# A causal convolution as matmuls: four phases to eight, tap blocks by transfer, and a new order of the first loads

### What is the reference?

```python
h = _rmsnorm(x, g_mix)
proj = h @ w_in                      # 1024 -> 4*1024 + 2*1024 + 1024 + 3*1024 columns
...
a, gt = jnp.split(glu_in, 2, axis=-1)
u = a * jax.nn.sigmoid(gt)
ext = jnp.concatenate([conv_buf.astype(u.dtype), u], axis=1)
y = lax.conv_general_dilated(ext, conv_w[:, None, :].astype(u.dtype), (1,), 'VALID',
                             dimension_numbers=('NWC', 'WIO', 'NWC'),
                             feature_group_count=D_CONV) + conv_b    # width 31, one filter per channel
y = _standardize(y) * ln_g.astype(jnp.float32) + ln_b.astype(jnp.float32)
y = jax.nn.silu(y).astype(glu_in.dtype) @ w_conv_out
```

### What was edited?

- Eight phases of 16 channels take the place of four phases of 32. There are 64 groups with five matmuls each, over 128 columns, in place of 32 groups with nine over 256.
- GpSimd no longer builds `Ab`. It zeroes the two buffers once a turn and casts the taps to a scratch tensor in DRAM; the queue of SyncE places them, four transfers per channel block, each 32 partitions by 8 groups by 320 bytes, on the block diagonal. The matmul reads its stationary matrix with a stride of five elements.
- The host orders the tokens of x by phase within each 128, so that `u` and `z` move with one transfer per channel block where there were four on one side.
- The conv state of the samples is ordered by the host as well, and is turned with 64 + 64 transposes in place of 128 + 128; the new token is put in place by VectorE.
- The first weight blocks come in three column pieces each, and the first turn begins with half (0, 0) after four row blocks, then (1, 0), (0, 1), (1, 1), with the other rows' transposes between.
- VectorE sums the convolution in one operation over four groups in place of two operations over one group each.

```diff
--- before.py
+++ after.py
-PH = 4
-NG = 32
-MT = 9
+PH = 8
+CG = 16
+NG = 64
+MT = 5
+HL = MT - 1
+GS = 8
+CB = 4
+TW = GS * CB * PH * MT
...
-    Ab = [tile("Ab%d" % i, [4, MT, 128], BF16, at=r_at + 9216 * i) for i in range(2)]
-    up = [tile("up%d" % i, [4, 8 + NP], BF16, at=r_at + 18432 + 2112 * i) for i in range(3)]
-    uc = [tile("uc%d" % i, [PH, NP], BF16, at=r_at + 24768 + 2048 * i) for i in range(2)]
+    Abf = [tile("Ab%d" % i, [128 * GS * MT], BF16, at=r_at + 10240 * i) for i in range(2)]
+    Ab = [t.rearrange("p (g j m) -> p g j m", g=GS, m=MT) for t in Abf]
+    up = [tile("up%d" % i, [GS, HL + NP], BF16, at=r_at + 20480 + 2112 * i) for i in range(3)]
+    uc = [tile("uc%d" % i, [PH, NP], BF16, at=at) for i, at in enumerate((r_at + 26816, sbfs1_at))]
...
-                for gi in range(8):
-                    g = 8 * q + gi
-                    for r in range(PH):
-                        ins = pe.transpose(PSB[b][32 * r:32 * r + 32, C(gi)], X9[:, r, 32 * g:32 * g + 32], ident_b)
+                for gi in range(16):
+                    ins = pe.transpose(PSB[b][:, 64 * gi:64 * gi + 64], X9[0:64, 16 * q + gi, :], ident_b[0:64, 0:64])
                 ins.then_inc(mm.s, mm.hit(*key))
             key = ("s", "X1")
             b, s, v = bank(key, a_out, *key)
             if v:
                 pe.wait_ge(s, v)
-            pe.wait_ge(x1ld.s, x1ld.at("all"))
+            pe.wait_ge(x1g.s, x1g.at("all"))
             for g in range(NG):
-                for r in range(PH):
-                    ins = pe.transpose(PSB[b][32 * r:32 * r + 32, g * SB:(g + 1) * SB], X1[0:SB, r, 32 * g:32 * g + 32],
-                                       ident_b[0:SB, 0:SB])
+                ins = pe.transpose(PSB[b][:, g * SB:(g + 1) * SB], X9[64:64 + SB, g, :], ident_b[64:64 + SB, 64:64 + SB])
...
+            if cc == 4:
+                pe.wait_ge(d_out.s, d_out.at("s", "y", 0))
+            for gi in range(GS):
                 for m in range(MT):
-                    pe.matmul(PS[CT][:, g * SB:(g + 1) * SB], Ab[cc % 2][:, gi, m, :],
-                              ext[:, g, m * SB:(m + 1) * SB] if m < 8 else extn[:, g, :], start=m == 0, stop=m == MT - 1)
+                    g = GS * cc + gi
+                    pe.matmul(PS[CT][:, g % 32 * SB:(g % 32 + 1) * SB], Ab[cc % 2][:, gi, :, m],
+                              ext[:, g, m * SB:(m + 1) * SB] if m < HL else extn[:, g, :], start=m == 0, stop=m == MT - 1)
...
+            def glu_half(cc, hf):
+                j, m = cc // 4, cc % 4
+                for name, free in (("ga", d_out), ("gg", a_out)):
+                    blk = P + (name, j)
+                    w = wblock(blk)
+                    if WI[blk] < 2:
+                        part = wfirst[name][min(m, 2)]
+                        pe.wait_ge(part.s, part.at("all"))
+                    if cc == 0 and name == "ga":
+                        pe.wait_ge(a_norm.s, a_norm.at(P + ("h", 4 * hf + 3), "T"))
+                    key = P + (name, cc, hf)
+                    b, s, v = bank(key, free, *key)
+                    if v:
+                        pe.wait_ge(s, v)
+                    group8(PS[b], lambda kc: w[:, kc, C(m)], lambda kc: actT[:, kc, H(hf)]).then_inc(mm.s, mm.hit(*key))
+                    last_of[blk] = key
+
             def glu(cc):
-                j, m = cc // 4, cc % 4
                 for hf in range(2):
-                    for name, free in (("ga", d_out), ("gg", a_out)):
-                        blk = P + (name, j)
-                        w = wblock(blk)
-                        if cc == 0 and name == "ga":
-                            pe.wait_ge(a_norm.s, a_norm.at(P + ("h", 4 * hf + 3), "T"))
-                        key = P + (name, cc, hf)
-                        b, s, v = bank(key, free, *key)
-                        if v:
-                            pe.wait_ge(s, v)
-                        group8(PS[b], lambda kc: w[:, kc, C(m)], lambda kc: actT[:, kc, H(hf)]).then_inc(mm.s, mm.hit(*key))
-                        last_of[blk] = key
+                    glu_half(cc, hf)
 
             def conv(cc):
                 a, us_ = Ab[cc % 2], up[(8 * u + cc) % 3]
-                pe.wait_ge(p_tap.s, p_tap.at(*P, "A", cc))
+                pe.wait_ge(tapld[cc % 2].s, tapld[cc % 2].at(u, cc))
...
-                    for gi in range(2):
+                    for gi in range(4):
                         for m in range(MT):
-                            ins = pe.matmul(PS[b][:, gi * NP:(gi + 1) * NP], a[:, 2 * gp + gi, m, :],
-                                            us_[:, 2 * gp + gi, m:m + NP], start=m == 0, stop=m == MT - 1)
+                            ins = pe.matmul(PS[b][:, gi * NP:(gi + 1) * NP], a[:, 4 * gp + gi, :, m],
+                                            us_[:, 4 * gp + gi, m:m + NP], start=m == 0, stop=m == MT - 1)
                     ins.then_inc(mm.s, mm.hit(*key))
...
-            if u == 0:
-                for c in range(NC):
-                    norm_T(P + ("h", c))
...
-            glu(0)
-            glu(1)
+            if u:
+                glu(0)
+                glu(1)
+            else:
+                for c in range(4):
+                    norm_T(P + ("h", c))
+                glu_half(0, 0)
+                for c in (4, 5):
+                    norm_T(P + ("h", c))
+                glu_half(1, 0)
+                for c in (6, 7):
+                    norm_T(P + ("h", c))
+                glu_half(0, 1)
+                glu_half(1, 1)
             for cc in range(8):
                 if cc + 2 < 8:
...
-            gate(0)
-            gate(1)
             if u:
+                gate(0)
+                gate(1)
                 halo_in(0)
+            else:
+                gate_half(0, 0)
+                for c in (6, 7):
+                    turned(P + ("h", c), actT)
+                gate_half(1, 0)
+                gate_half(0, 1)
+                for c in range(2):
+                    square_x(("mem", c))
+                act.wait_ge(xsld.s, xsld.at("h"))
+                s_square(("s", "h"), xts0, hs0, 32)
+                gate_half(1, 1)
             for cc in range(8):
...
+            def gated_half(cc, hf):
+                n = 8 * u + cc
+                key = P + ("ga", cc, hf)
+                dve.wait_ge(mm.s, mm.at(*key))
+                dve.wait_ge(a_out.s, a_out.at(*P, "gg", cc, hf))
+                if hf == 0 and n >= 2:
+                    dve.wait_ge(ust[n % 2].s, ust[n % 2].at((n - 2) // 8, (n - 2) % 8))
+                t = tar(P + ("gg", cc, hf))
+                if last and hf:
+                    dve.tensor_tensor(tail[:, cc, :].rearrange("p (n r) -> p r n", r=PH),
+                                      PS[BANK[key]][:, 384:512].rearrange("p (r n) -> p r n", r=PH)[:, :, 12:16],
+                                      t[:, 384:512].rearrange("p (r n) -> p r n", r=PH)[:, :, 12:16], ALU.mult)
+                dve.tensor_tensor(uc[cc % 2][:, :, hf * 64:(hf + 1) * 64].rearrange("p r (k n) -> p k r n", n=CG),
+                                  PS[BANK[key]].rearrange("p (k r n) -> p k r n", r=PH, n=CG),
+                                  t.rearrange("p (k r n) -> p k r n", r=PH, n=CG), ALU.mult).then_inc(
+                    d_out.s, d_out.hit(*key))
...
-                    for gi in range(2):
-                        bias = cvp[:, 0, 4 * cc + 2 * gp + gi:4 * cc + 2 * gp + gi + 1]
-                        if (cc, gp) == (0, 0):
-                            ins = dve.tensor_scalar(accS[:, gi, :], ps[:, gi * NP:(gi + 1) * NP], bias, None, ALU.add)
-                        else:
-                            if gi == 0:
-                                dve.wait_ge(d_out.s, d_out.at(*P, "accS", *((cc, 0) if gp else (cc - 1, 1))))
-                            ins = dve.scalar_tensor_tensor(accS[:, gi, :], ps[:, gi * NP:(gi + 1) * NP], bias, accS[:, gi, :],
-                                                           ALU.add, ALU.add)
+                    if (cc, gp) == (0, 0):
+                        dve.wait_ge(d_norm.s, d_norm.at("bias sums"))
+                        ins = dve.tensor_tensor(accS, ps.rearrange("p (a b) -> p a b", a=4),
+                                                sml[:, 44:48].unsqueeze(2).broadcast_to([128, 4, NP]), ALU.add)
+                    else:
+                        dve.wait_ge(d_out.s, d_out.at(*P, "accS", *((cc, 0) if gp else (cc - 1, 1))))
+                        ins = dve.tensor_tensor(flat(accS), ps, flat(accS), ALU.add)
...
+            def new_token_by_group(r):
+                if r == 0:
+                    dve.wait_ge(x1ld.s, x1ld.at("all"))
+                    dve.wait_ge(x1z.s, x1z.at("zeros"))
+                dve.tensor_copy(X9[64:64 + SB].rearrange("p g (c r) -> p g c r", r=PH)[:, :, :, r],
+                                X1n[96:96 + SB, r, :].rearrange("p (g c) -> p g c", c=CG)).then_inc(x1g.s, x1g.hit("all"))
...
+        def first_blocks():
+
```

(133 more changed lines are left out.)

201 lines of the change are left out of this document (105 added, 96 removed).

### What did one profiled run look like?

How to read it: one execution, slowest core, us unless ns; L and a number is a source line. 1 busy time by engine, 2 the same in 40 slices (tenths; PEclk the granted TensorE clock), 3 DMA queues, 4 the chain that set the end, 5 groups by cost and what they waited for, 6 DMA issues and landing times.

```text
span 1564.9 us, 29435 instructions; the slowest of 8 cores (1557.2 to 1564.9 us)
## 1 busy us (share of the span) xinstructions
PE 1461.1 (93%) x9718; PEld 765.1 (49%) x9718; DVE 816.6 (52%) x1474; ACT 640.3 (41%) x1134; POOL 566.5 (36%) x570
## 2 busy tenths in 40 slices
PE   2899999999999989999889799899999999999997
PEld 1456445454644544444444565454555455444443
DVE  2357676565653544444455357764665245434345
ACT  4222557463745454243443113676646124302102
POOL 2666566352254220111126466565515431000002
PEclk9899999999999999999999899999999999999999
DMA  9665795677689999998878465725457285745523
GB/s 232 131 117 106 119 194 84 135 148 152 151 160 218 219 187 182 165 174 155 161 140 186 118 110 81 134 56 71 55 95 116 49 142 76 99 65 70 75 34 115
DMA packets 170937, 198.63 MB, mean 127 GB/s; under 512 B 7918, under 2 KB 152558, under 8 KB 170618
## 3 DMA queue, kind: packets, MB, share of 16 engines
q0 software_dynamic: 92544, 106.31, 49.1%
q1 hardware_dynamic: 78250, 90.45, 20.1%
HBM read 265.68 MB, written 39.31 MB: 195 GB/s over the span
## 4 chain that ended last, share of the span: by engine, by line
PE 81%; issue 4%; DVE 4%; ACT 4%; DMA 4%; POOL 3%; DVEq 0%; ACTq 0%; POOLq 0%; SPq 0%
PE ps L496 67%; PE ps L778 4%; DMA wtab<-taps 2%; DMA xin<-xp 1%; PE ps L599 1%; POOL Ab L2255 1%; PE ps L611 1%; PE ps L1027 1%; PE ps L1002 1%; DVE td L1751 1%; PE ps L887 1%; PE ps L907 1%; PE ps L916 1%; POOL qT L2289 1%; PE ps L507 1%
## 5 line engine op out<-in xcount | busy, mean ns | idle before, releaser
L496 PE MATMUL ps<-actT,wbuf 128*128 128x512 bf16 x2304 | 518.7, 383 | 14.5 <-DMA wbuf<-w_in 6.8
L496 PEld LDWEIGHTS ps<-actT,wbuf 128*128 128x128 bf16 x2304 | 223.4, 99 | 280.4 <-issue 30.8
L496 PE MATMUL ps<-wbuf,actT 128*128 128x512 bf16 x1536 | 355.0, 381 | 4.0 <-ACT zTs L1521 1.4
L496 PE MATMUL ps<-wbuf,rT 128*128 128x512 bf16 x1024 | 230.7, 383 | 0.1
L496 PEld LDWEIGHTS ps<-wbuf,actT 128*128 128x128 bf16 x1536 | 146.4, 98 | 168.7 <-issue 12.6
L2124 DVE SCALAR_TENSOR_TENSOR rT<-ps,ta 128x512 bf16<-128x512 f32 x128 | 88.2, 691 | 143.0 <-ACT ta L1561 143.0
L1561 ACT ACTIVATE ta<-ps 128x512 f32<-128x512 f32 x128 | 76.3, 597 | 205.7 <-PE ps L496 204.0
L496 PEld LDWEIGHTS ps<-wbuf,rT 128*128 128x128 bf16 x1024 | 98.6, 99 | 118.2 <-issue 7.5
L2255 POOL TENSOR_TENSOR Ab<-wtab,chant 128x1152 bf16<-128x1152 bf16 x64 | 133.4, 2118 | 57.5 <-PE ps L778 44.0
L2144 DVE TENSOR_TENSOR merged<-ps,merged 128x512 f32<-128x512 f32 x128 | 88.0, 690 | 109.2 <-PE ps L496 108.2
L1751 DVE TENSOR_TENSOR td<-ps,cs 128x512 f32<-128x512 f32 x128 | 79.7, 683 | 31.3 <-PE ps L496 17.7
(11 more groups left out here) (252 smaller groups left out, 2008.1 us busy)
## 6 DMA issues: line engine op xcount, KB each, us to landing
wbuf<-w_in POOLq DMA_DIRECT2D x40, 1024.0 KB, 14.1
S32s<-sret SPq DMA_DIRECT2D x32, 512.0 KB, 9.5
srs<-S32s SPq DMA_DIRECT2D x32, 512.0 KB, 9.3
wbuf<-w_up POOLq DMA_DIRECT2D x16, 1024.0 KB, 16.7
wbuf<-w_dn POOLq DMA_DIRECT2D x16, 1024.0 KB, 12.4
Kb<-ck POOLq DMA_DIRECT2D x16, 512.0 KB, 14.5
Vb<-cv POOLq DMA_DIRECT2D x16, 512.0 KB, 12.8
yp<-merged SPq DMA_DIRECT2D x16, 512.0 KB, 2.7
```

The source lines that it names most:

```text
L496: ins = pe.matmul(out, lhsT(kc), rhs(kc), start=kc == 0, stop=kc == 7)
```

### What were the times without the change?

| what | value |
|---|---|
| median of 3 runs | 1569.8 us (1566.84 to 1570.32) |
| span of the profiled execution | 1564.9 us on the slowest core |
| spans of the eight cores | 1557.2 to 1564.9 us |
| busy: TensorE / its weight loads / VectorE / ScalarE / GpSimd | 1461.1 / 765.1 / 816.6 / 640.3 / 566.5 us |
| DMA busy in the first slice of 39 us | 90% or more, 232 GB/s |

### What did the forecast say?

TensorE, busy 93% of the span, was taken to set the time. The terms -25 + 2 - 6 - 8 + 6 = -31 us gave about 1540 us, range 1524 to 1562 us.

### Faster or slower?

Change in run time: +5.6%.

The kernel became slower. After the change it took 1665.1 us (median; 1570.1 us before, measured beside it), a ratio of 1.056 with a 95% interval of 1.049 to 1.064. Medians here are over all executions of a kernel, while ratios and their intervals use only the executions in which neither die of the chip ran slower than usual.

The account below looks back on a forecast made before the run.

Parts of the forecast that it names:

- given back, 6 us: Tap blocks queued behind u's store, then tap casts and smaller u and z pieces: +6 us of lost time in all.
- a term of 3 us: Tap casts reading 5.2 MB near a DMA-bound start, and 256-byte pieces slowing u and z: +3 us together.
- -8 us: Start of the kernel: column pieces and a first half needing only four row blocks let TensorE begin earlier, 8 us saved.
- -25 us: Prompt's convolution: 640 matmuls of 128 columns at 72 ns, 46 us in place of 70.7 us, 25 us saved.
- +2 us: Sample matmuls of the convolution: growing from 288 to 320 adds 2 us.
- -6 us: Sample transposes: 128 in place of 256, at about 50 ns each, saves 6 us.
- the rival that the prediction named, strided weights: Convolution: stride-five weight loads unhidden at twice 101 ns, 58 us more, kernel about 1605 us; slower given 0.08.

### Why was the prediction wrong?

It forecast 1540 us and faster; the kernel took 1665 us. The size of the gain in the prompt's convolution came out, but the way that the taps take to the weight buffers was mis-sized by far, and three smaller terms were off too.

**The main cause.** Building the tap matrices moved from GpSimd, where TensorE had not waited for it, to 64 transfers in the one in-order queue that also carries u to DRAM and back, fed by casts of 5.2 MB. With the placing left out the kernel took 1590.3 us instead of 1665.1 us; with the casts left out as well it took 1561.6 us. By the ratios to the kernel before (1.056, 1.011, 0.995) placing costs 71 us, the casts 25 us, and the rest of the change gives 7 us. By the profiled spans (1664.2, 1584.9, 1559.0 us) the two cost 79 and 26 us, and 13 of the 79 lie in a stretch of lower clock that other kernels with all 64 placements did not have. What is left, 66 us, is close to the 69 us for which TensorE waited for tap blocks. The terms are the steps of that order: the casts alone were not taken out, and the kernels without placements multiply by zeros.

**The failed step: "given back, 6 us".** The prediction took 3 us for one wait for a tap block, that of block 6 in the second turn, and 3 us for casts and small pieces. It put no duration on what that block has to wait for. The trace shows them: the store of the last u took 3.7 us, three of the block's four placements then held the queue for 5.4 us, and the fourth landed 13.4 us after that. TensorE waited 21.4 us for this block and 69 us for tap blocks in six waits, three of them in the first turn, of which the prediction counted none. Another store of u in the second turn took 16.0 us. The casts, which shared a term of 3 us, were worth some 25 us. With the placements issued ahead of u's store, all else as in the change, the second stage fell from 115.6 to 88.9 us and the kernel took 1630.0 us: the place in the queue matters. In the first turn that edit won nothing, as 27.5 us went to the last block's placement, which it had not moved. With the same bytes in runs of 2560 bytes instead of 320 the kernel took 1648.8 us, the first stage was 2.4 us longer and the second 3.8 us shorter: piece size is not the main point. The Trainium skill, page "DMA: Bandwidth & Descriptors", section "Specifications", asks for transfers of at least 512 bytes for the full rate; here longer pieces cut the eight first issues from 27.9 to 4.4 us, but the next store took 27.7 us to land. That it shared the DMA engines with other transfers is the likely reason; no run separates them.

**The start, "-8 us".** The first convolution cannot start before the first u has gone out and come back, and the prediction looked only at when the first GLU could begin. In the change this trip began at 75.1 us, behind the memory rows and eight tap placements, where it had begun at 50.3 us. With neither tap path nor the wait that holds the queue for the first weights it began at 49.95 us, and the first convolution at 61.2 us instead of 66.9 us: the reordering is worth at most these 5.7 us. Lifting that wait alone, with the tap path in place, did not move the first convolution (92.0 against 91.2 us): u was sent 12 us earlier and needed 12 us more to land.

**The convolution, "-25 us".** The size came out: 640 matmuls of 128 columns at an assumed 72 ns; with no waits for taps they took 46.5 us, 73 ns each, 24 us less than before. In part that is luck. The 72 ns was put between the paces of two other matmuls, and the lower one, 48 ns, was misread (next paragraph). And the 73 ns is a mean of two levels: in the kernel after, 40 of these matmuls took 2.28 us at full clock (2.4 GHz), 57 ns each, and 4.43 us at half clock (1.2 GHz), 111 ns each. Over that whole kernel they took 52.3 us, 82 ns each. The Trainium skill, page "TensorE: Matmul & The Clock Gate", section "Back-to-back issue gap", gives about 81 ns for 128 columns, which neither level shows, and about 131 ns for 512 columns, where the kernel before took 225 ns (518.7 us over 2304 matmuls); the measurement decides.

**The samples, "+2 us" and "-6 us".** The prediction took 48 ns for a matmul of 16 columns, from two groups with 8.3 and 5.4 us of busy time. The records of the two groups overlap in time, and together they are 8.6 us: 288 matmuls, 30 ns each. The 320 after take 13.9 us, 43 ns each. That is 5 us more, of which the count explains 1. Where nothing was waited for, 36 took 0.89 us before, 25 ns each, and 40 take 1.57 us after, 39 ns each. What differs is the weights, now read with a stride of five elements: their load's record went from 96 to 131 ns at its median. So the rival that the prediction named, strided weights, seems to exist at a fraction of its feared size, but a kernel with the same layout and contiguous weights was not run. The 6 us for halving the 256 transposes of the samples did not come: the 256 had taken 3.3 us, 13 ns each where 50 ns was assumed, and the 128 took 3.8 us in the kernel with neither tap path nor hold of the queue. (The 1605 us of that rival do not follow from its own terms either: 1570 + 58 + 2 - 6 - 8 + 6 is 1622 us.)

**What the layout is worth.** In the kernel with neither tap path nor hold of the queue the prompt's convolution took 24 us less and the samples 5 us more, and TensorE's idle time in the two stages rose by some 17 to 20 us, nearly all of it waits for u, which the shorter work no longer covers. Both stages lasted as long as before, to 0.3 us. Its profiled span is 5.8 us shorter: the start gives 5.7 us and the stretch between the stages 5.5 us, and the part behind the second convolution takes 5.0 us back.

**The clock.** In the profiled execution of the change the part after the convolution took 627.7 us, against 610.4 us before and 613.6 to 617.5 us in the six experiments. The 3 to 7 us that all of them have over the kernel before were not traced. The windows of TensorE (busy times of PE, PEld, DVE, ACT, POOL, granted clock, DMA share, GB/s) show where the rest went:

```profile
1042.00:1111.00 69.00, 64.61 (x292) 30.93 (x291) 49.38 (x92) 49.84 (x115) 37.24 (x34) 0.80 0.56 113
1115.00:1203.00 88.00, 84.03 (x390) 39.64 (x389) 41.74 (x86) 39.82 (x69) 41.37 (x43) 0.84 0.30 47
1204.00:1664.00 460.00, 450.23 (x2760) 226.17 (x2759) 220.92 (x372) 144.91 (x285) 101.73 (x121) 0.99 0.45 82
```

For some 155 us the granted clock was near 0.81, neither of the two usual levels. About 10 to 14 us of the 99 lie there. On the slowest core of none of the experiments did such a stretch follow the second convolution, though three of them have all 64 placements, so the placements do not bring it on by themselves, and what did is open. Differences of 11 to 16 us in total time between these kernels and the change say little for that reason, and the stage times above are the better witness. The stretch is probably not of the one profiled execution alone: in the two others of the change that agree with it in time, the slowest core had a mean granted clock of 0.933 and 0.937, against 0.935 in the profiled one and 0.945 to 0.956 in the three experiments with all placements. The idle time in the stages also costs clock: from 50 to 95 us, where TensorE was busy 7.2 of 45 us, the granted clock was 0.55. That is why its busy time did not fall with the shorter convolution: the same 3840 matmuls of 512 columns in the two largest groups took 873.7 us before and 892.5 us after.

### What carries over to other kernels?

Work on an engine that nobody waits for cost nothing here; the same work as transfers in a queue that carries a critical round trip did. Before moving it, write down the queue's order, and for each item what it waits for, how long its issue takes, and how long it takes to land under the load of that stretch, not at its best. When an operand's layout changes, also look at the users that gain nothing from it: the sample matmuls paid 5 us in a layout that came with the prompt's tap blocks. And before a group's busy time is divided by its count, or two groups are added, look whether their records overlap in time: a pace read as 48 ns was 30 ns.

### What did the runs show of the hardware that was not expected?

- Placements of 80 KB in 256 pieces of 320 bytes took between 0.3 and 11.4 us only to issue, though 0.49 us at the median; in 32 runs of 2560 bytes the longest issue was 2.2 us and the median 0.45 us. The landings stayed slow: 7.2 us at the median against 8.1 us, up to 29.3 and 24.8 us.
- A store of 256 KB of u that was sent 12 us earlier, with the queue no longer held, landed at the same time: 24 us after its issue in place of 12 us.
- Matmuls of 16 columns, each with its own weight load, followed each other in 25 ns with contiguous weights and in 39 ns with weights of stride five, where nothing was waited for; with 128 columns and such weights it was 57 ns at full clock.
- A granted clock near 0.81 held for about 155 us on the slowest core in one profiled execution, around and after the end of the second convolution. All four cores of its die show it, two of the four on the other die for a shorter time, and the last two do not. The Trainium skill, page "TensorE: Matmul & The Clock Gate", section "Seeing it yourself", names a limiter at 13/16 of the clock, which is 0.81, and has it hold for a whole die; the level agrees with this trace, the die as a unit only for one of the two, and no run here shows what set it off.
